# Mixture stage of a hybrid decoder trunk: the order of the weight tiles of two experts in the first three pairs

**Profiler page.** One profiled execution on the slowest core, in us unless ns is written; L12 is line 12 of the kernel. 1 busy time (PEld: TensorE's weight loads), 2 busy tenths in 40 slices (PEclk: granted clock), 3 DMA queues, 4 the chain that ended last, 5 costly groups with the idle time before them and its releaser, 6 DMA issues.

```text
span 1495.9 us, 18527 instructions
## 1 busy us (share of the span) xinstructions
PE 1437.1 (96%) x6840; PEld 976.6 (65%) x6840; DVE 995.1 (67%) x1271; ACT 747.6 (50%) x977; POOL 18.6 (1%) x27
## 2 busy tenths in 40 slices
PE   7989999999999899999999999999999989999998
PEld 2835787888789778674666556756465655565573
DVE  2578788888659899764666646765654555655563
ACT  3565544444455896353446445644453444545361
POOL 0000000000000000000100000000000000000000
PEclk9999999999999999999999999999999999999999
DMA  9878698888366545679999999999999999999996
GB/s 361 330 248 292 240 396 303 301 295 301 103 217 185 162 161 204 261 288 409 364 412 406 411 374 416 418 420 420 409 420 413 420 420 418 413 420 414 420 419 247
DMA packets 118201, 506.01 MB, mean 338 GB/s; under 512 B 13779, under 2 KB 16492, under 8 KB 83032
## 3 DMA queue, kind: packets, MB, share of 16 engines
q1 hardware_dynamic: 115640, 496.51, 85.6%
q0 software_dynamic: 2464, 8.24, 1.6%
HBM read 502.52 MB, written 2.32 MB: 337 GB/s over the span
## 4 chain that ended last, share of the span: by engine, by line
PE 74%; DVE 10%; DMA 7%; ACT 6%; issue 3%; SPq 0%; DVEq 0%; ACTq 0%
PE acc L2685 16%; PE acc L2693 16%; PE acc L2686 16%; PE acc L3187 15%; DVE w_lo L1581 3%; ACT w_hi L1038 2%; DVE cv L2308 2%; DMA raw_rest<-in_moe_w_down 1%; DMA raw<-in_moe_w_down 1%; PE xb L3071 1%; DMA mod<-in_moe_w_gu 1%; PE acc L2834 1%; DMA mod<-in_moe_w_down 1%; DMA raw<-in_ada_w 1%; ACT dec L1487 1%
## 5 line engine op out<-in xcount | busy, mean ns | idle before, releaser
L1581 DVE TENSOR_TENSOR w_lo<-raw,w_hi 128x1024 fp32r<-128x1024 f32 x356 | 427.3, 1221 | 136.6 <-ACT w_hi L1038 126.1
L1038 ACT ACTIVATE w_hi<-raw 128x1024 fp32r<-128x1024 f32 x356 | 371.0, 1057 | 249.1 <-PE acc L2693 157.7
L2685 PE MATMUL acc<-w_hi,g_hi 128*128 128x512 f32 x448 | 179.3, 400 | 4.0 <-ACT w_hi L1038 3.9
L2686 PE MATMUL acc<-w_hi,g_lo 128*128 128x512 f32 x448 | 174.8, 390 | 0.0
L2685 PE MATMUL acc<-w_hi,a_hi 128*128 128x512 f32 x384 | 155.4, 405 | 8.5 <-ACT z_s L1404 7.7
L2686 PE MATMUL acc<-w_hi,a_lo 128*128 128x512 f32 x384 | 151.4, 394 | 0.0
L2693 PE MATMUL acc<-w_lo,g_hi 128*128 128x512 f32 x448 | 139.1, 392 | 4.1 <-DVE w_lo L1581 4.1
L3187 PE MATMUL acc<-raw,g_s 128*64 128x512 f32 x592 | 131.6, 594 | 0.5 <-DMA raw<-in_moe_w_gu 0.5
L2693 PE MATMUL acc<-w_lo,a_hi 128*128 128x512 f32 x384 | 119.5, 392 | 0.0
L1581 DVE TENSOR_TENSOR w_lo<-mod,w_hi 128x1024 fp32r<-128x1024 f32 x66 | 78.5, 1221 | 60.0 <-ACT w_hi L1038 58.2
L2685 PEld LDWEIGHTS acc<-w_hi,g_hi 128*128 128x128 f32 x448 | 84.2, 188 | 38.4 <-issue 12.7
(11 more groups left out here) (417 smaller groups left out, 2057.3 us busy)
## 6 DMA issues: line engine op xcount, KB each, us to landing
raw<-in_moe_w_gu SPq DMA_DIRECT2D x136, 1024.0 KB, 14.8
raw<-in_moe_w_down SPq DMA_DIRECT2D x66, 1024.0 KB, 16.5
raw<-in_ada_w SPq DMA_DIRECT2D x96, 512.0 KB, 6.0
mod<-in_moe_w_gu SPq DMA_DIRECT2D x40, 1024.0 KB, 13.8
raw<-in_ffn_w_gu SPq DMA_DIRECT2D x56, 512.0 KB, 5.9
mod<-in_moe_w_down SPq DMA_DIRECT2D x23, 1024.0 KB, 16.3
raw_more<-in_moe_w_gu SPq DMA_DIRECT2D x22, 1024.0 KB, 14.3
raw<-in_ssm_w_in SPq DMA_DIRECT2D x40, 512.0 KB, 5.0
```

The lines of the kernel that those rows point to most:

```text
L1038: act.activation(w_hi[:, w % SPLIT, :], raw_tile(no), ACT.Copy).then_inc(hi_ready, 1)
L1581: dve.tensor_tensor(w_lo[:, w % SPLIT, :], raw_tile(no), r32(w_hi[:, w % SPLIT, :]), ALU.subtract).then_inc(raw_used, 1)
L2685: pe.matmul(o, l_hi[:, k, rows_], hi[:, col:col + HALF], start=new, stop=False)
L2686: pe.matmul(o, l_lo[:, k, rows_], hi[:, col:col + HALF], start=False, stop=False)
```

**Starting point.**

- median of three runs: 1496.96 us
- the profiled execution: 1497.73 us, of which the span is 1495.9
- TensorE (PE) busy: 1437.1 us, 96%
- VectorE (DVE) busy: 995.1 us, 67%
- ScalarE (ACT) busy: 747.6 us, 50%
- DMA, whole span: 506.01 MB, mean 338 GB/s
- mean granted clock of TensorE: 0.991
- chain that ended last: PE 74%, DVE 10%, DMA 7%, ACT 6%, issue 3%

**Computes.**

```python
def swiglu(h, w_gu, w_down):
    g, u = jnp.split(h @ w_gu, 2, axis=-1)
    return (jax.nn.silu(g) * u) @ w_down

def moe_swiglu(h, w_router, w_gu, w_down):
    logits = (h @ w_router).astype(jnp.float32)
    top_vals, top_idx = lax.top_k(logits, TOP_K)
    top_w = jax.nn.softmax(top_vals, axis=-1)
    combine = ...            # weight of each expert for each token
    out = jnp.zeros_like(h)
    for e in range(N_EXPERTS):
        out = out + combine[..., e:e + 1] * swiglu(h, w_gu[e], w_down[e])
    return out
```

**Modification.** In the first pair the small expert's first two units already went ahead of the large one's second unit. The change does the same in the pairs with r = 1 and 2, so that only the last pair (r = 3) keeps the strict alternation.

```diff
@@ -420,7 +420,7 @@
         large, small_ = units(2 * r), units(2 * r + 1)
         ahead = LARGE_AHEAD
         order_ = [tile for u in large[:ahead] for tile in u]
-        if r == 0:
+        if r < EXPERTS // 2 - 1:
             order_ += small_[0]
             small_ = small_[1:]
         for u, later in enumerate(small_):
```

**After the run.** The edit hardly moved the run time (+0.24%).

| | before | after |
|---|---|---|
| median of 11 runs | 1496.45 us (1494.38 to 1497.39) | 1499.44 us (1497.41 to 1500.92) |
| profiled execution, its span | 1497.73, 1495.9 us | 1497.67, 1495.9 us |
| TensorE busy | 1437.1 us | 1435.3 us |
| chain that ended last: PE, DVE, ACT, DMA | 74%, 10%, 6%, 7% | 75%, 10%, 6%, 5% |

The ratio after to before is 1.0024, 95% interval 1.0015 to 1.0032. The change makes the kernel slower, by 3.0 us in the medians. Subtracting the two spans would show nothing, so the loss has to be read stretch by stretch.

What follows compares the result with a forecast made beforehand. Weights arriving at a fixed beat bound it. TensorE gains 3.4 us of work in pairs 1 and 2 each, reaching pair 3 4.7 us late against 3.8 covered: +0.9 on 1496.96 gives 1497.9 us; 8-in-10 range 1496.0 to 1500.6.

Steps and rivals of the forecast that it cites:

- Pair 2: Its start, after pair 1 in the new order: forecast at 1069.5 us, where before had 1064.84.
- The landing of L3's head in pair 2: First weights of the large expert's fourth unit, due 16 tiles before the old fifth unit's: 1181.15 us.
- The cost c of a unit whose head has just landed: Lateness of a large unit's end when TensorE waited for its first weights: 5.0 us, ends 2.7 and 5.4.
- The rule of the Trainium skill: DMA waits between matmul bursts can slow TensorE's clock each time; at both fourth large units 5.4 us each, sum +1.3.
- The beat of 1.266: Weight arrival per tile from pair 2's fifth large unit to pair 3's: 212.74 us for 168 tiles.
- the faster rival: Homes freed sooner behind pair 1's dry stretch bring the weights' beat to 1.256 us: 1.8 us faster, 1495.2; chance 0.06.
- S0 with S1: The small expert's first two units in a row on TensorE, pairs 1 and 2: 28.07 us, +0.31 over two alone.
- The stop before S4 and the stretch S4 to the pair's end: Stop of 1.42 us before the fifth small unit, then 73.95 us to the pair's end, +1.51 over the old order.
- Pair 3: Its start: forecast at 1283.8 us, 4.7 later than 1279.07, where 3.8 us of lateness is covered.
- the margin of 0.3 us: Slack of a weight load in pair 3, due at 1317.4 against 1317.7 us, before the DMA engines run dry.
- The rival's price: Slower rival, DMA engines dry in pair 3: all 4.0 us lost gives +4.0 to +6.7, about 1502 us; chance 0.14.
- the absorbed case: TensorE reaches pair 3 less than 3.8 us late and the weights' landing decides as before: 1497.0 us; chance 0.27.

Runs made afterwards that it cites:

- after_again: The changed kernel run and profiled once more, nothing altered: 1498.68 us, ratio 1.0018 to the kernel before.
- p2_only: Kernel before with the new order in pairs 0 and 2 only, pair 1 in strict alternation: 1498.01 us, ratio 1.0008.
- after_prods: Changed kernel with the small expert's products on VectorE two list places later: 1499.32 us, ratio 1.0018 to the kernel before.
- adds_later2: Changed kernel with the adds of a large expert's output two small tiles later in the first three pairs: 1494.02 us, ratio 0.9983 to before.
- before_adds: Kernel before with the adds of a large expert's output two small tiles later in the first three pairs: 1494.55 us, ratio 0.9994.

**Why the prediction came out as it did.**

The forecast was 1497.9 us with no change that can be measured as the likeliest (0.80), and 0.15 for slower. The kernel is slower by 3.0 us (2.2 to 4.8 by the interval of the ratio); 1499.44 lies in the range, but the case that was given 0.80 did not come. One of the prediction's own signs of being wrong appeared, a DMA share under 0.95 around 1310 us (0.68 and 0.76 in two windows). Counted from the start of pair 1, step by step:

- **Pair 2** was forecast to start 1069.5 - 854.86 = 214.6 us after pair 1 and did so at 215.2, in after_again at 213.8, where the lower clock did not fall in pair 1.
- **The landing of L3's head in pair 2** was forecast at 1181.15 - 854.86 = 326.3 us and came at 1178.86 - 852.47 = 326.4, in after_again at 325.8 and in p2_only at 325.7. Right within 0.6, although the queue ran short in pair 2 as well: 324 and 358 GB/s in the two windows of 4 us from 1096 us on in after, where p2_only, whose pair 2 is not late, moved 420 and 410.
- **The cost c of a unit whose head has just landed** is the step that failed. It was taken as 5.0, with 5.4 as its upper end. The stretch from that landing to pair 3 is 103.64 us, less 22.26 + 1.42 + 73.95 = 97.63 leaves c = 6.0, and the same in after_again and p2_only. Its parts in the trace are 1.1 from the landing to the first multiply, 0.4 at the first two tiles, 2.8 at the stop (2.62 of it idle) and 1.7 behind it. The lower clock is 1.6 of this: in pair 1 of after_again, without it, c was 102.03 - 97.63 = 4.4. The row of 5.40 that I took c from had the lower clock too, but not the `pick_w` of 0.5 us behind the products, which is nearly all of the 0.6 from there to 6.0. The other 0.4 I gave away by going below 5.40, towards the 2.72 of pair 3, and that row was misread: 1413.98 is the landing of L4's second tile. From its head at 1412.71 pair 3's c was 3.99. The rule of the Trainium skill (TensorE: Matmul & The Clock Gate, "HAM oscillation — how this bites in real kernels") that I set against the row was the better guide for pair 2: the clock fell behind the stop at L3 in all three profiles with the change there. It does not hold each time, as pair 1 of after_again shows. By it the sum was +1.3 us, by the measured c it is +1.9.
- **The beat of 1.266** rests on the same misreading. From head to head it is 1412.71 - 1201.24 = 211.47 us for 168 tiles, 1.259 each, so that 0.5 us of the faster rival's 1.8 were there at most.
- **S0 with S1** were 27.68 us and not 28.07. This was wrong, and without effect, since a wait for weights followed.
- **The stop before S4 and the stretch S4 to the pair's end**: 1.43 and 73.95 us, as forecast.
- **Pair 3** was forecast to start 4.7 us late. Counted from pair 1 it is 430.03 - 424.21 = 5.8 late in after, 5.3 in after_again and 5.1 in p2_only.
- **That the weights of pair 3 land on the old beat** is the second step that failed, and not through c alone. The prediction put the point from which the queue runs dry at about 5 us of lateness. By that the lateness of 5.1 to 5.8 us would have cost 0.1 to 0.8 us; the landing came 2.1 to 2.3 us later, and 1.6 in after_prods at a lateness of 5.2. With later adds pair 3 is 2.4 to 3.2 us late (2.7 in adds_later2: 1278.30 - 851.39 = 426.91) and the landing is within 0.4 us of before. So the point lies between 3.2 and 5.1 us, and nearer to the first if each us beyond it counts once (an estimate: 5.8 - 2.3 = 3.5, 5.1 - 2.2 = 2.9, 5.2 - 1.6 = 3.6). Which term of the margin of 0.3 us was wrong, no run takes apart. The rival's price was wrong too: it took all 4 us as lost and came to 1502, but the landing moved by 2.3 at most. The prediction held that TensorE's lateness would hide such a part, and it hid nearly all of it. TensorE alone would have ended L4 at 1416.17 + 21.37 + 0.18 = 1437.72 in after, and the landing made it 1437.94. The dry queue added 0.2 us there, 0.6 in after_again (1438.88 and 1439.50) and 0.9 in p2_only (1438.41 and 1439.29). The rest of the loss is TensorE's lateness, as the forecast had it.
- **The sum.** Forecast 1439.0 - 854.86 = 584.1 us, measured 585.47 and 585.34: 1.3 and 1.2 us more, made of +1.0 for c, 0.1 or -0.5 for the landing of L3's head, and +0.2 or +0.6 for the dry queue. So 0.9 became 2.3 in the trace. The medians say 3.0 and 2.5, and what lies between is inside their intervals.
- **The base.** I took the median of three runs, 1496.96 us. More runs gave 1495.9 to 1496.45. That is 0.5 us or more of the forecast's height and hid a part of the miss. In part it is luck that the time lies in the range.

That the absorbed case did not come needs no more than c. What stays open is why the slow clock falls behind the stop in some executions, ahead of it in others and in a few not at all, at which lateness the queue of pair 3 runs dry, and whether pair 2 alone costs as much in time as the whole change.

**What to carry to other kernels.**

When transfers set the pace and buffers come back only by use, a delay of the engine that uses them can be free in one stage and not in the next: pair 1's was taken back, pair 2's was not. It is paid, through the landings too, when the next stage begins late enough to leave the queue dry. Find that margin in us before moving work, and allow for an error in it: here it was reckoned at 5 us, 2.4 to 3.2 us of delay left the landing in place within 0.4, and 5.1 to 5.8 did not. Compare profiles from a point at which the executions are in step, since whole spans here scattered by more than the change was worth. Read a landing's row for which tile it is before taking a cost from it.

**What the runs showed of the hardware.**

A stop of 2.6 us with TensorE idle was followed by the lower clock in all three profiles with the change in pair 2 (windows of 4 us at 0.57 to 0.69), and in pair 1 in one of two executions of the same kernel (L3 28.59 us with it, 26.98 without): the cost behind the stop is 1.6 us. Stops of 2.1 us in L4 of pair 2 were followed by it in before and not in before_adds (25.60 and 24.07 us). Stops of 1.3 and 1.4 us before S4 and at the adds left it at 1.00. In adds_later2 the clock was already low from 1180 to 1184 us (0.57), behind a stop of only 1.64 us. A slow stretch that fell ahead of the stop cost nothing (27.03 us). When the queue of weight loads ran dry, it moved 285 and then 176 GB/s in two windows of 2 us, and 385 in the next.
